# Output product with four common column blocks, a first expert selection in two halves, and first U rows in V buffers

**Profiler page.** How to read it: one execution, slowest core, us unless ns; L and a number is a source line. 1 busy time by engine, 2 the same in 40 slices (tenths; PEclk the granted TensorE clock), 3 DMA queues, 4 the chain that set the end, 5 groups by cost and what they waited for, 6 DMA issues and landing times.

```text
span 2320.3 us, 21860 instructions
## 1 busy us (share of the span) xinstructions
PE 1996.8 (86%) x8106; PEld 1154.8 (50%) x8106; DVE 1368.7 (59%) x2140; ACT 467.4 (20%) x1015; POOL 1046.5 (45%) x927
## 2 busy tenths in 40 slices
PE   6999999999999999897987988877777777777777
PEld 4443348888888888763543544422222222222222
DVE  5645964788773534755565566466556665655644
ACT  3117740334430000211101101110110111111011
POOL 0012332899980100154545545555555455555552
PEclk9999999999999999999999999999999999999999
DMA  9967894445558989799999999999999999999996
GB/s 338 330 224 206 306 310 157 137 146 148 153 157 279 355 302 308 269 408 395 416 419 414 417 421 422 421 422 421 421 421 422 422 422 421 421 422 422 421 422 271
DMA packets 253977, 789.32 MB, mean 340 GB/s; under 512 B 25608, under 2 KB 171216, under 8 KB 178480
## 3 DMA queue, kind: packets, MB, share of 16 engines
q0 software_dynamic: 83792, 574.96, 60.8%
q1 hardware_dynamic: 158400, 203.53, 26.7%
q10 hardware_dynamic: 11680, 9.44, 1.3%
HBM read 774.20 MB, written 9.47 MB: 338 GB/s over the span
## 4 chain that ended last, share of the span: by engine, by line
DMA 37%; PE 21%; issue 2%; POOL 2%; DVE 1%; ACT 0%; DVEq 0%; POOLq 0%
DMA vb<-in_peer_v,eidx 35%; PE ps L2179 12%; PE ps L2071 4%; PE ps L2119 4%; DMA nT<-in_peer_u,eidx 2%; POOL vb L1709 1%; PE ps L2098 1%; POOL nT L1709 1%; DVE nT L2032 0%; PE ps L2086 0%; POOL mT L1709 0%; DVE h L2003 0%; DVE f L2002 0%; DVE h L2010 0%; DVE oh L1967 0%
## 5 line engine op out<-in xcount | busy, mean ns | idle before, releaser
L2179 PE MATMUL ps<-vb,diag 128*128 128x512 f32 x2048 | 947.7, 609 | 268.7 <-DMA vb<-in_peer_v,eidx 260.5
L2179 PEld LDWEIGHTS ps<-vb,diag 128*128 128x128 f32 x2048 | 377.2, 192 | 827.3 <-DMA vb<-in_peer_v,eidx 423.9
L1709 POOL DMA_INDIRECT vb<-in_peer_v,eidx x256 | 416.7, 1628 | 534.1 <-PE ps L2179 500.5
L2032 DVE CUSTOM_DVE_ANT_0 nT<-nT,f 128x2048 f32<-128x2048 f32 x170 | 389.5, 2292 | 353.9 <-DMA nT<-in_peer_u,eidx 351.3
L1323 PE MATMUL ps<-nT,w_ring 128*128 128x256 f32 (+1 forms) x1472 | 381.6, 417 | 0.0
L1323 PEld LDWEIGHTS ps<-nT,w_ring 128*128 128x128 f32 x1472 | 276.2, 190 | 95.6 <-issue 65.9
L2032 DVE CUSTOM_DVE_ANT_0 mT<-mT,f 128x2048 f32<-128x2048 f32 x86 | 197.0, 2292 | 179.1 <-DMA mT<-in_peer_u,eidx 179.0
L1848 ACT ACTIVATE gel<-hd 128x2 f32<-128x2 f32 (+1 forms) x130 | 26.4, 204 | 1110.6 <-DVE hd L2032 1110.6
L1709 POOL DMA_INDIRECT nT<-in_peer_u,eidx x170 | 178.2, 1048 | 67.4 <-issue 52.6
L1709 POOL DMA_INDIRECT mT<-in_peer_u,eidx x86 | 90.0, 1046 | 151.5 <-PE ps L2071 125.6
L2119 PE MATMUL ps<-fT,w_ring 128*128 128x256 f32 x448 | 99.1, 379 | 0.6 <-ACT scol L1766 0.6
(11 more groups left out here) (374 smaller groups left out, 2105.1 us busy)
## 6 DMA issues: line engine op xcount, KB each, us to landing
w_ring<-in_w_ada SPq DMA_DIRECT2D x80, 1024.0 KB, 7.5
w_ring<-in_w_in SPq DMA_DIRECT2D x50, 1024.0 KB, 7.8
w_ring<-in_w_ada POOLq DMA_DIRECT2D x16, 1024.0 KB, 5.6
w_ring<-in_peer_w_query SPq DMA_DIRECT2D x16, 1024.0 KB, 25.0
w_ring<-in_w_out SPq DMA_DIRECT2D x10, 1024.0 KB, 6.9
w_ring<-in_w_proj_b SPq DMA_DIRECT2D x8, 1024.0 KB, 9.8
w_ring<-in_w_proj_a SPq DMA_DIRECT2D x8, 1024.0 KB, 7.3
vb<-in_w_out SPq DMA_DIRECT2D x5, 1024.0 KB, 11.9
```

The lines of the kernel that those rows point to most:

```text
L1709: pool.indirect_dma_start(ring[m % n], None, table, bass.IndirectOffsetOnAxis(ap=eidx[:, i % 3, j:j + 1], axis=0))\
L2032: v.tensor_tensor_reduce(ub[m % n_u], ub[m % n_u], f[:, i // HEADS], 1.0, 0.0, ALU.mult, ALU.add, hd[:, i % 2, m % K:m % K + 1]).then_inc( ...
L2179: last = pe.matmul(ps[:, 4 * tile + c, :], diag[:, m % NDIAG], vb[m % NV][:, c * 512:(c + 1) * 512], start=(r == 0), stop=(r == HEADS * K ...
```

**Starting point.**

- median of 3 runs: 2322.37 us (2320.89 to 2322.85)
- span of the profiled execution: 2320.3 us
- TensorE busy (matmul): 1996.8 us, 86%
- VectorE busy: 1368.7 us, 59%
- GpSimd busy: 1046.5 us, 45%
- ScalarE busy: 467.4 us, 20%
- bytes moved by DMA: 789.32 MB, mean 340 GB/s
- of these by the gathers (queue q0): 574.96 MB, 60.8% of 16 engines' span
- the chain of waits that ended last: DMA 37% of the span, TensorE 21%, GpSimd 2%, VectorE 1%

**Reference program.**

```python
def merge(z, ya, yb):
    ...
    return m @ w_out
...
def peer_ffn(t, w_query, sub_keys, expert_u, expert_v):
    ...
    def block(xb):                       # 128 tokens
        q = (xb @ w_query).astype(F32).reshape(TOKEN_BLOCK, PEER_HEADS, 2, PEER_HALF)
        s = jnp.einsum('thsc,snc->thsn', q, sk)
        sv, si = lax.top_k(s, PEER_TOPK)
        cand = (sv[:, :, 0, :, None] + sv[:, :, 1, None, :]).reshape(TOKEN_BLOCK, PEER_HEADS, kk)
        cand_idx = (si[:, :, 0, :, None] * N_KEYS + si[:, :, 1, None, :]).reshape(TOKEN_BLOCK, PEER_HEADS, kk)
        top_s, top_pos = lax.top_k(cand, PEER_TOPK)
        e_idx = jnp.take_along_axis(cand_idx, top_pos, axis=-1)
        g = jax.nn.softmax(top_s, axis=-1)
        u = expert_u[e_idx]
        v = expert_v[e_idx]
        act = jax.nn.gelu(jnp.einsum('td,thkd->thk', xb, u).astype(F32))
        return jnp.einsum('thk,thkd->td', (g * act).astype(t.dtype), v)
...
h_lat = h_lat + mod_l[2] * mix_lat
f_lat = modulate(rmsnorm(h_lat, g_norm2[layer]), mod_l[3], mod_l[4])
h_lat = h_lat + mod_l[5] * peer_ffn(f_lat, ...)
```

**Modification.** The number of column blocks that are computed for both tiles goes from five to four; the first tile then takes four blocks alone, and the second tile takes them later in the order 5, 6, 7, 4. The weights of these four blocks are held in eight buffers: the second tile's still unused half of two arrays, the five V buffers and one row buffer. TensorE puts the first half of the second tile's block 5 in front of the first tile's transposes, and the first scores between two parts of its second half. The first head's selection is split: the eight best experts are found and handed to GpSimd, and then the other eight. U rows 0 to 4 go into the V buffers, and the first four dot products come before the second tile's norm. U row m is gathered further ahead of the V rows at the start, by ten rows, a lead that falls by one every twelve rows to four. The second tile's query for head 0 moves behind the first V rows, and that of head 1 stays ahead of them; the query of head 2 moves from rows 2 and 6 to rows 6 and 10.

```diff
-NBOTH = 5
+NBOTH = 4
 GROUP, LAG = 2, 4
+FIRST_LAG, LAG_STEP = 10, 12
 HALF_AT, SCORES_AT, COPY_AT = (2, 6), 9, 12
+FIRST_HALF_AT, FIRST_SCORES_AT, FIRST_COPY_AT = (6, 10), 13, 15
+EARLY_GROUP = 2
+SECOND_QUERY_AT, SECOND_SCORES_AT = 2, 4
+SECOND_QUERY_COPY_AT, SECOND_SCORES_COPY_AT = 6, 9
...
         for c in range(NBOTH, NFIN):
             plan_held(c)
+            if c < NFIN - 1:
+                plan_last()
         plan_last()
+        query_done = [3, 2] + [c + 2 for c in range(2, NFIN)]
+        pairs_before = n_pairs[0]
         for c in range(NFIN):
-            q_at.append((first_half(w_q, c, next_slot()), second_half(w_q, c, next_slot(), q_full, c + 2)))
+            q_at.append((plan(w_q[:, 0:UK, c * COLS:(c + 1) * COLS], next_slot(),
+                              (unit_done, pairs_before + query_done[c] - 1)),
+                         second_half(w_q, c, next_slot(), q_full, query_done[c])))
             if c == 0:
                 for _ in range(3):
                     plan_last()
                 n_slot[0] = (n_slot[0] + 2) % RING
+                plan_last()
...
-    rows_behind = {m: LAG - 1 - (m - (NI * K - 3 * GROUP)) // GROUP for m in range(NI * K - 3 * GROUP, NI * K)}
+
+    def behind(m):
+        last = NI * K - 3 * GROUP
+        if m >= last:
+            return LAG - 1 - (m - last) // GROUP
+        if m < NV + 2:
+            return m + 1
+        if m < FIRST_LAG + LAG:
+            return m - LAG + 1
+        return max(LAG, FIRST_LAG - max(0, m - K) // LAG_STEP)
...
-        parts = [(c, (0, 1)) for c in range(NBOTH)] + [(c, (i,)) for i in range(2) for c in range(NBOTH, NCH)]
+        squared = cand2
+        parts = [(c, (0, 1)) for c in range(NBOTH)] + [(c, (0,)) for c in range(NBOTH, NCH)]
+        parts += [(c, (1,)) for c in list(range(NBOTH + 1, NCH)) + [NBOTH]]
...
-        ub += [norm2, gate1, scale2, shift2]
+        ub = [norm2] + ub + [gate1, scale2, shift2]
         vb = [vb_all[:, r] for r in range(NV)]
-        held = [vb_all[:, r].rearrange("p (k n) -> p k n", k=UK) for r in range(NV)]
-        held += [norm2.rearrange("p (k n) -> p k n", k=UK)]
+        held = [f[:, 1].rearrange("p (k n) -> p k n", k=UK),
+                fT[:, 1].rearrange("p k n -> p (k n)").rearrange("p (k n) -> p k n", k=UK)]
+        held += [r.rearrange("p (k n) -> p k n", k=UK) for r in vb + [norm2]]
+        NU = len(ub)
+
+        def u_buffer(m):
+            return vb[m] if m < NV else ub[(m - NV) % NU]
+
+        def u_landed(m):
+            return (v_in[m], 16) if m < NV else (u_in[(m - NV) % NU], 16 * ((m - NV) // NU + 1))
+
+        def v_landed(m):
+            return v_in[m % NV], 16 * (m // NV + 2)

...
-            def gather(m, table, ring, landed, used):
+            def gather(m, table, row, landed):

                 i, j = divmod(m, K)
-                n = len(ring)
-                if m >= n:
-                    pool.wait_ge(used, m - n + 1)
-                pool.indirect_dma_start(ring[m % n], None, table,
+                pool.indirect_dma_start(row, None, table,
                                         bass.IndirectOffsetOnAxis(ap=eidx[:, i % 3, j:j + 1], axis=0))\
-                    .then_inc(landed[m % n], 16)
-            tu, tv = t["peer_u"][0], t["peer_v"][0]
+                    .then_inc(landed, 16)
+
+            def gather_u(m):
+
+                if m < NV + 1:
+                    pool.wait_ge(out_full, NCH + m // 2 + 1)
+                elif m < NV + 3:
+                    pool.wait_ge(out_full, len(parts))
+                elif m == NV + 3:
+                    pool.wait_ge(out_used, len(parts))
+                elif m == NV + 4:
+                    pool.wait_ge(hr_done, NCH + 1)
+                elif m == NV + 5:
+                    pool.wait_ge(f_ready, 8)
+                    store_gate2()
+                else:
+                    pool.wait_ge(u_used, m - NU + 1)
+                gather(m, t["peer_u"][0], u_buffer(m), u_landed(m)[0])
+
+            def gather_v(m):
+
+                if m < NV:
+                    pool.wait_ge(u_used, m + 1)
+                else:
+                    pool.wait_ge(v_used, m - NV + 1)
+                gather(m, t["peer_v"][0], vb[m % NV], v_in[m % NV])
+
             n_v = 0
             for m in range(NI * K):
                 if m % K == 0:
-                    pool.wait_ge(idx_ready, m // K + 1)
-                if m == 0:
-                    pool.wait_ge(out_full, len(parts))
-                if m == 2:
-                    pool.wait_ge(h_ready, NBOTH)
-                if m == 3:
-                    pool.wait_ge(out_used, len(parts))
-                if m == 4:
-                    pool.wait_ge(f_ready, 8)
-                    store_gate2()
-                gather(m, tu, ub, u_in, u_used)
-                while n_v <= m - rows_behind.get(m, LAG):
-                    gather(n_v, tv, vb, v_in, v_used)
+                    pool.wait_ge(idx_ready, m // K + (2 if m else 1))
+                if m == K // 2:
+                    pool.wait_ge(idx_ready, 2)
+                gather_u(m)
+                while n_v <= m - behind(m):
+                    gather_v(n_v)
                     n_v += 1
             for m in range(n_v, NI * K):
-                gather(m, tv, vb, v_in, v_used)
+                gather_v(m)

...
+                if g == EARLY_GROUP:
+                    query_copy(1)
+                    score_copy(1)
...
+            HK = K // 2
+            half_sum = cand[:].rearrange("p (a b) -> p a b", b=K)
+
+            def sums_of(a, b):
+                na, nb = a.stop - a.start, b.stop - b.start
+                return v.tensor_tensor(half_sum[:, a, b], sv[:, 0, a].unsqueeze(2).to_broadcast([P, na, nb]),
+                                       sv[:, 1, b].unsqueeze(1).to_broadcast([P, na, nb]), ALU.add)
+
+            def experts_of(ranks, n):
+
+                step(v.tensor_scalar(pab[:, 0, ranks], pos[:, ranks], 4, None, ALU.logical_shift_right))
+                step(v.tensor_scalar(pab[:, 1, ranks], pos[:, ranks], 15, None, ALU.bitwise_and))
+                step(v.tensor_copy(pf[:, :, ranks], pab[:, :, ranks]))
+                for s in range(2):
+                    step(v.tensor_tensor(oh[:, s, 0:HK, 0:n], iota16[:, 0:n].unsqueeze(1).to_broadcast([P, HK, n]),
+                                         pf[:, s, ranks].unsqueeze(2).to_broadcast([P, HK, n]), ALU.is_equal))
+                    step(v.tensor_tensor(oh[:, s, 0:HK, 0:n], oh[:, s, 0:HK, 0:n],
+                                         sif[:, s, 0:n].unsqueeze(1).to_broadcast([P, HK, n]), ALU.mult))
+                step(v.tensor_reduce(ef[:, 0:2, ranks], oh[:, :, 0:HK, 0:n], AX.X, ALU.add))
+                step(v.scalar_tensor_tensor(ef[:, 2, ranks], ef[:, 0, ranks], float(NKEYS), ef[:, 1, ranks],
+                                            ALU.mult, ALU.add))
+                v.tensor_copy(eidx[:, 0, ranks], ef[:, 2, ranks]).then_inc(idx_ready, 1)
+
+            def select_first_half():
+
+                first = slice(0, HK)
+                v.wait_ge(sc_done, 1)
+                for s in range(2):
+                    step(v.max(sv[:, s, first], scores[:, 0, s, :]))
+                    step(v.max_index(si[:, s, first], sv[:, s, first], scores[:, 0, s, :]))
+                step(v.tensor_copy(sif[:, :, first], si[:, :, first]))
+                step(sums_of(first, first))
+                step(v.max(ts[:, 0, first], cand[:]))
+                step(v.max_index(pos[:, first], ts[:, 0, first], cand[:]))
+                experts_of(first, HK)
+                v.wait_ge(idx_ready, 1)
+
+            def select_second_half():
+
+                first, second = slice(0, HK), slice(HK, K)
+                for s in range(2):
+                    step(v.match_replace(cut[:, s], sv[:, s, first], scores[:, 0, s, :], LOWEST))
+                    step(v.max(sv[:, s, second], cut[:, s]))
+                    step(v.max_index(si[:, s, second], sv[:, s, second], cut[:, s]))
+                step(v.tensor_copy(sif[:, :, second], si[:, :, second]))
+                step(v.match_replace(cand[:], ts[:, 0, first], cand[:], LOWEST))
+                step(sums_of(first, second))
+                step(sums_of(second, slice(0, K)))
+                step(v.max(ts[:, 0, second], cand[:]))
+                step(v.max_index(pos[:, second], ts[:, 0, second], cand[:]))
+                v.tensor_scalar(sml[:, 0, 0:1], ts[:, 0, 0:1], -1.0, None, ALU.mult).then_inc(top_ready, 1)
+                experts_of(second, K)
+                v.wait_ge(idx_ready, 2)

...
+            def dots(rows):
+                for m in rows:
+                    i = m // K
+                    v.wait_ge(*u_landed(m))
+                    v.tensor_tensor_reduce(u_buffer(m), u_buffer(m), f[:, i // HEADS], 1.0, 0.0, ALU.mult,
+                                           ALU.add, hd[:, i % 2, m % K:m % K + 1]).then_inc(u_used, 1)
+
             v.wait_ge(iota_ready, 1)
```

(149 more changed lines are left out.)

42 lines of the change are left out of this document (19 added, 23 removed).

**Estimate beforehand.** The prediction took the kernel as bounded by DMA from about 990 us on. An earlier gather start (7 and 5 us, together 12) plus about 2 us from small pockets made 14 us: 2308 us expected, range 2300 to 2317.

**After the run.** About level: a run takes 0.29% less time than it did.

The changed kernel takes 2316.26 us (median of 14 runs, 2313.14 to 2331.07), the kernel before beside it 2323.43 us: a ratio of 0.9971 with a 95% interval of 0.9960 to 0.9982. By the ratio it is faster by 6.7 us, just under half of the 14 us that were forecast. The profiled execution has a span of 2314.6 us, against 2320.3 us before.

What follows compares the result with a forecast made beforehand.

Steps and rivals of the forecast that it cites:

- The end is a start plus fixed bytes: From about 990 us on: DMA-bound at 421 GB/s, so the end is when unbroken transfers begin plus unchanged bytes.
- The start comes earlier, by 12 us: First gather, at 976.2 us before: about 7 us from half a common block spared, 5 us from choosing eight experts first.
- A longer lead of the U rows bridges TensorE's queries and brings another 2 us: Small DMA pockets after the start: the longer U lead bridges TensorE's queries, about 2 us gained.
- TensorE keeps up, 69 us per head against 85 us: Per head: two query halves and sixteen rows cost TensorE 69 us, against 85 us for 34 transfers of 1.05 MB.
- The rival that was named: Second tile's later query holds back the second head's indices; gathers stop 20 us, time 2328 us; chance of slower 0.06.

**Why half of the predicted gain did not come.**

**The end is a start plus fixed bytes: right.** The forecast took the gathers as bound by DMA. In the stretch 1440 to 2280 us both kernels move 421 GB/s, and the gathers of both move 574.96 MB. What the change won or lost is decided ahead of that.

**The start comes earlier, by 12 us: it came 17.5 us earlier.** Three parts add up. The first tile's last output block reached VectorE at 937.80 us instead of 944.52, 6.7 us earlier (forecast about 7). From there to the first scores took 15.3 us instead of 20.1, 4.8 us that were not forecast: in the changed kernel TensorE runs 16 instead of 32 matmuls of the second tile ahead of the transposes (3.62 against 7.07 us), and 6 instead of 12 ahead of the scores (1.30 against 2.76 us). From the first scores to the first gather took 5.5 us instead of 11.6, 6.0 us less (forecast 5). The forecast put the late first gather of before down to the selection alone. The line of that gather names TensorE's last output block as what it waited for; the experts were known at 975.1 us, almost at the same time, so both had to come earlier, and the change moved both.

That a gain near the forecast's 12 us came of this is partly luck, as 17.5 us of earlier start did not give 17.5 us of transfers. From 950 to 990 us the DMA carried 326 and 331 GB/s against 212 and 235 before, a gain of 10.0 us at 421 GB/s, and 8.8 us of these 40 are still unused. GpSimd waited 0.94, 4.73 and 2.59 us there for TensorE to use up the weights in buffers that the next U rows go to. What filling this gap is worth was not tried.

**A longer lead of the U rows bridges TensorE's queries and brings another 2 us: this is the step that failed.** The kernel before had one small pocket, where GpSimd waited 14.81 us for the second head's experts; it did fill (411 GB/s from 1050 to 1070 us against 346, an estimate of 3.1 us at 421 GB/s). But the changed kernel also selects that head earlier (1019.4 against 1066.5 us), so it is not shown that the longer lead had a part in it. And right behind it stood a new pocket, which is the main cause of the shortfall: the third head's scores came too late, and the gathers stopped for want of U buffers. The change itself had moved that head's query back, so that its scores came behind 13 V rows instead of 9, at 1077.93 instead of 1057.60 us, and the forecast had no term for this move. The transferred bytes show the price, window by window. From 870 to 1070 us the changed kernel gained 5.0 MB on the kernel before, 11.8 us at 421 GB/s (4.2 MB of it from 950 to 990 us); from 1070 to 1110 us it lost 3.1 MB, 7.4 us (291 and 395 GB/s against 420 and 421). The net 4.4 us compare with 5.7 us between the spans of the two profiled executions. With the third head's query and scores moved to earlier places among the V rows, so that the scores again stood behind 9 of them, and nothing else changed, these windows carried 411 GB/s each and the kernel took 2310.92 us, a ratio of 0.9942 (0.9929 to 0.9955) instead of 0.9971. So the other half of the gain was there: 13 us, close to the 14 us forecast.

**TensorE keeps up, 69 us per head against 85 us: right on average, and no help.** A head's worth of work against a head's worth of transfers says nothing on when one result is there. TensorE hardly took part in the head start: its first V row began at 1007.23 us instead of 1011.12, 3.9 us earlier, while the gathers began 17.5 us earlier. The gathers could run ahead only as far as the buffers go, six for U and five for V. In front of the third head's scores TensorE had 13 V rows and two other queries to do, so VectorE had the scores at 1079.6 us, 39.11 us after it had come to them. VectorE computes the dot products in the same program behind that selection, the dot products free the U buffers, and GpSimd stopped for 25.41 us at the next U row with the V gathers behind it: the V gather that followed started 0.30 us after that U gather ended, while TensorE had already been waiting for a V row. The Trainium skill, in "PSUM — Partial Sum Buffer", section "Engine vs sequencer instructions", says that the queues of ScalarE, VectorE and GpSimd are strictly first in, first out; the trace agrees, as one wait of VectorE (39.11 us) held the dot products behind it, and one wait of GpSimd (25.41 us) the V gather behind it.

**The rival that was named: the right kind of stop, at another head.** The forecast's strongest way to the other side was a selection of the second head that comes too late, with the gathers stopped for 20 us and 2328 us as the time. The second head's selection was indeed a stop of 9.14 us for GpSimd, the third head's one of 25.41 us. But the price was read wrongly. A stop of the issuing engine is not a stop of the transfers: rows already issued kept the DMA busy, and of 25.41 us only about 7 were lost.

**The start still counts where nothing spends it.** With the third head's query early, holding the first gather back until all 16 experts were known started it 8.1 us later and cost 4.9 us (2315.84 against 2310.92 us). In the changed kernel itself the same edit cost 1 us by the ratios and about 3 us by the medians (2319.82 us); these two costs are not far enough apart to call the difference shown.

**The early dot products are part of the gain.** With the first four of them put behind the second tile's norm, the kernel took 2323.24 us, a ratio of 1.0005 (0.9991 to 1.0018): the V gathers came later, ScalarE waited 15.99 us for a store that GpSimd issues behind them, and the third head's scores came 4.7 us later than in the changed kernel; the span of the profiled execution was 5.4 us longer (2320.0 against 2314.6 us).

**What to carry to other kernels.**

When a transfer-bound stage is started earlier, go through the programs of the engines in order and ask for each result that the transfers will need next how early it can be there; the busy time per round does not tell it. When the change also moves such a result back, give that move a price of its own. A lead between two streams is worth only as many rows as there are buffers, and a blocking selection in the program that also frees those buffers turns a late result into a stop of the issue queue. Where such a stop appears, bringing its producer a few places forward can be worth as much as the change itself: here another 6.7 us by the ratios, for four numbers.

**What the runs showed of the hardware.**

TensorE's idle time in the hand-over can be paid twice. In the changed kernel it waited 8.25 us for the second tile's norm; from 986 to 996 us its granted clock was 0.61 in the mean, so for part of that time it stood at the lower of its two levels, 1.2 instead of 2.4 GHz, and the query that followed took 16.24 us where two halves at full clock take 2 x 6.91 = 13.8 us. But with the third head's query early the wait was 8.25 us too, the mean clock of the same stretch was 0.83, and the query took 14.05 us. So the second price was 2.2 us in one execution and almost nothing in the other, and the length of the wait alone does not settle it. The first line is from the changed kernel, the second from the one with the early query:

```profile
989.31 16.24 PE L2243 MATMUL ps<-fT,w_ring 128*128 128x256 f32 x64 [0.78 <-ACT fT L1803]
```

```profile
990.11 14.05 PE L2243 MATMUL ps<-fT,w_ring 128*128 128x256 f32 x64 [0.78 <-ACT fT L1803]
```

The Trainium skill, in "TensorE: Matmul & The Clock Gate", section "What's actually happening", has the half rate as the state of an idle array, which activity releases; the trace agrees, with a mean granted clock of 0.61 behind the wait and 1.00 from 996 to 1006 us.

The issue of a gather took GpSimd between 0.93 and 3.06 us in these stretches, with the same shape each time; what the longer ones waited for was not tried.
